# Load order, value stores and merge stores of a hybrid attention and recurrent encoder layer

**Trace summary.** The page is one execution under the profiler, slowest core; times in us unless marked ns, Lnnn a source line. Parts: engine busy times, 40 slices in busy tenths (PEclk is TensorE's granted clock), DMA queues, the critical chain, the costliest instruction groups (busy, mean ns, idle before and its releaser), DMA issues.

```text
span 2888.5 us, 49063 instructions
## 1 busy us (share of the span) xinstructions
PE 2737.6 (95%) x19010; PEld 1831.8 (63%) x19010; DVE 1622.5 (56%) x3112; ACT 1274.7 (44%) x2459; POOL 301.9 (10%) x264
## 2 busy tenths in 40 slices
PE   5889999999989989999997999999999999999997
PEld 1346666666658877545996666666666666666665
DVE  2875555464636655576686766666667765211112
ACT  2777465564636655112455544545444553100000
POOL 0000000000007669500222000000000000000000
PEclk8999999999999999999999999999999999999999
DMA  7531212122273444356543111111111136233311
GB/s 278 157 98 56 71 67 102 67 81 71 72 197 83 107 107 179 111 208 216 134 122 90 45 59 59 59 58 46 59 59 59 59 126 228 73 96 96 96 41 41
DMA packets 213571, 291.08 MB, mean 101 GB/s; under 512 B 58576, under 2 KB 163024, under 8 KB 208672
## 3 DMA queue, kind: packets, MB, share of 16 engines
q1 hardware_dynamic: 203488, 277.44, 30.3%
q10 hardware_dynamic: 8848, 8.74, 0.9%
q0 software_dynamic: 1072, 2.65, 0.2%
HBM read 201.96 MB, written 89.46 MB: 101 GB/s over the span
## 4 chain that ended last, share of the span: by engine, by line
PE 48%; DVE 5%; POOL 4%; DMA 2%; ACT 2%; issue 2%; ACTq 0%; SPq 0%; DVEq 0%; POOLq 0%
PE ps L2391 46%; POOL arena L888 2%; PE ps L2491 2%; DMA arena<-in_w_mod_rest 2%; DVE arena L2096 1%; ACT arena L1306 1%; POOL arena L880 1%; POOL arena L881 1%; DMA merged<-arena 1%; DVE arena L2086 1%; DVE arena L2070 0%; DVE arena L2062 0%; DVE arena L1995 0%; DVE arena L2082 0%; DVE arena L2072 0%
## 5 line engine op out<-in xcount | busy, mean ns | idle before, releaser
L2391 PE MATMUL ps<-arena 128*128 128x352 f16 (+1 forms) x15048 | 2095.8, 301 | 32.3 <-ACT arena L1052 10.9
L2391 PEld LDWEIGHTS ps<-arena 128*128 128x128 f16 x15048 | 1414.6, 97 | 714.6 <-issue 19.2
L2276 DVE SCALAR_TENSOR_TENSOR arena<-ps,arena 128x352 f32<-128x352 f32 (+1 forms) x64 | 29.9, 490 | 351.0 <-PE ps L2391 300.0
L1366 ACT ACTIVATE arena<-ps 128x352 f32<-128x352 f32 x264 | 119.6, 464 | 198.5 <-PE ps L2391 198.5
L1542 ACT ACTIVATE arena<-arena 128x352 f32<-128x352 f32 x48 | 23.9, 498 | 407.4 <-DVE arena L2276 407.4
L2491 PE MATMUL ps<-arena 128*128 128x424 f16 (+1 forms) x960 | 177.9, 348 | 7.3 <-DVE arena L1995 6.8
L2103 DVE SCALAR_TENSOR_TENSOR arena<-arena 128x512 f16<-128x512 f32 x154 | 103.7, 688 | 128.2 <-ACT arena L1330 128.2
L2477 PE MATMUL ps<-arena 128*128 128x64 f32 (+2 forms) x1200 | 152.4, 273 | 0.5 <-DVE arena L1959 0.5
L2491 PEld LDWEIGHTS ps<-arena 128*128 128x128 f16 x960 | 93.6, 98 | 91.0 <-DVE arena L1995 9.1
L2477 PEld LDWEIGHTS ps<-arena 128*128 128x128 f32 (+2 forms) x1200 | 146.7, 194 | 2.5 <-issue 0.6
L1034 ACT ACTIVATE arena<-ps 128x352 f32<-128x352 f32 x192 | 83.1, 462 | 141.0 <-PE ps L2391 140.8
(11 more groups left out here) (203 smaller groups left out, 2588.5 us busy)
## 6 DMA issues: line engine op xcount, KB each, us to landing
arena<-in_w_up SPq DMA_DIRECT2D x44, 512.0 KB, 3.9
ffn_hidden<-arena SPq DMA_DIRECT2D x44, 512.0 KB, 3.3
arena<-ffn_hidden SPq DMA_DIRECT2D x5, 3872.0 KB, 18.8
arena<-gates SPq DMA_DIRECT2D x8, 2112.0 KB, 9.7
arena<-in_w_proj SPq DMA_DIRECT2D x32, 512.0 KB, 4.4
gates<-arena SPq DMA_DIRECT2D x16, 1024.0 KB, 8.0
arena<-in_w_mod_rest SPq DMA_DIRECT2D x32, 512.0 KB, 3.7
arena<-in_w_down SPq DMA_DIRECT2D x7, 1408.0 KB, 6.0
```

The lines of the kernel that those rows point to most:

```text
L1366: act.activation(fcp[(0, 1, 2, 0)[i]][q], ps[:, bank_of((0, 2, 3, 4)[i], q), 0:CF], ACT.Copy, scale=CSF)\
L2391: mm = pe.matmul(out, wt[:, k, wp, :], act_t[:, k, hp], start=(first and k == 0 and n == 0), stop=(last and k == K - 1 and n == 2), skip_g ...
```

**Old kernel.**

- time, median of 3 runs: 2890.29 us (2881.82 to 2890.39)
- profiled execution: time, span: 2890.29 us, 2888.5 us
- PE busy: 2737.6 us (95%)
- VectorE busy: 1622.5 us (56%)
- ScalarE busy: 1274.7 us (44%)
- 0 to 35 us: PE busy, DMA traffic: 9.53 us, 364 GB/s
- 117 to 131 us (value stage): PE, DVE, ACT busy: 10.98, 12.47, 11.88 us
- 1196 to 1370 us (merge stage): PE, DVE, ACT busy: 163.34, 126.14, 36.42 us

**Reference program.**

```
shift, scale, gate = split(silu(c) @ mod_mix_w + b, 3)
h = rmsnorm(x, g) * (1 + scale) + shift
q, k, v, rx, rg, ga, gb = split(h @ w_in)
attn = chunk_band_attention(q, k, v)              # 8 heads of 64, a band of 8 chunks of 64 tokens
rnn  = rg_lru(conv4(rx)) * gelu(rg)
merged = sigmoid(ga) * (attn @ w_branch[:512]) + sigmoid(gb) * (rnn @ w_branch[512:])
x = x + gate * (merged @ w_out)
# then a gated ConvFFN over x with its own modulation, and a last rmsnorm
```

**Change tried.** The bias table gets a semaphore of its own, so that ScalarE waits for the parameters alone. At the start the first two token tiles and column groups are issued right after the first block of modulation weights; the value weights are issued after a wait for the third block. ScalarE makes the high part of the value weights after the fourth modulation row instead of before it. In the value stage SyncE issues the value stores of a group ahead of the next token tiles. In the merge stage the two semaphores of the stores become one, the store of a tile's first half, issued at the fourth block, moves behind the fifth with the others and is cut by halves of the prompt for both parts, and the first block of the next tile waits for all four stores.

```diff
--- before.py
+++ after.py
@@ -223,6 +223,7 @@
 
 
         par_loaded = sem("par_loaded")
+        tab_loaded = sem("tab_loaded")
         tab_ready = sem("tab_ready")
         bias_rows_stored = sem("bias_rows_stored")
         band_stored = sem("band_stored")
@@ -313,7 +314,7 @@
         d_step = sem("d_step")
         d_mhi = sem("d_mhi")
         d_mlo = sem("d_mlo")
-        m_stored = [sem(f"m_stored{i}") for i in range(2)]
+        m_stored = sem("m_stored")
         crow_loaded = sem("crow_loaded")
         crow_sig = sem("crow_sig")
         ada_step = sem("ada_step")
@@ -505,19 +506,19 @@
                              a["w_mod"][4 * g:4 * g + 4].rearrange("f p k m -> p f (k m)")).then_inc(mw_loaded[g], 16)
 
             sp.dma_start(par, a["params"]).then_inc(par_loaded, 16)
-            sp.dma_start(tab[0:8, :], a["rel_table"]).then_inc(par_loaded, 16)
+            sp.dma_start(tab[0:8, :], a["rel_table"]).then_inc(tab_loaded, 16)
             modulation_weights(0)
+            token_tile(0)
+            token_tile(1)
+            column_group(0)
+            column_group(1)
             modulation_weights(1)
             sp.wait_ge(mw_loaded[0], 16)
             modulation_weights(2)
-            token_tile(0)
-            token_tile(1)
             sp.wait_ge(mw_loaded[1], 16)
             modulation_weights(3)
+            sp.wait_ge(mw_loaded[2], 16)
             sp.dma_start(wv_raw, a["w_v"]).then_inc(wv_loaded, 16)
-            column_group(0)
-            column_group(1)
-            sp.wait_ge(mw_loaded[2], 16)
             token_tile(2)
             token_tile(3)
             column_group(2)
@@ -546,12 +547,12 @@
 
             n = 0
             for p in range(NP):
+                for _ in V_TILES[p - 1] if p else ():
+                    value_store(n)
+                    n += 1
                 for t in (2 * p + 5, 2 * p + 6):
                     if t < NTOK:
                         token_tile(t)
-                for _ in V_TILES[p - 1] if p else ():
-                    value_store(n)
-                    n += 1
                 if p and p + 2 <= NP:
                     sp.wait_ge(n_lo, N_COUNT[p - 1, 5])
                     sp.wait_ge(n_sum, 4 * p)
@@ -715,8 +716,7 @@
                     if m + 2 < KT:
                         out_tile(m + 2)
                 if f == KT - 1:
-                    sp.wait_ge(m_stored[0], 16 * (KT - 1))
-                    sp.wait_ge(m_stored[1], 48 * (KT - 1))
+                    sp.wait_ge(m_stored, 64 * (KT - 1))
                     merged_tile(mT01[0], 0, 0, KT - 1, mt_loaded[0])
                     sp.wait_ge(dm_used, 32)
                     merged_tile(mT01[1], 1, 0, KT - 1, mt_loaded[1])
@@ -724,8 +724,7 @@
             x_tile(0)
             x_tile(1)
             sp.wait_ge(e_split, KT)
-            sp.wait_ge(m_stored[0], 16 * KT)
-            sp.wait_ge(m_stored[1], 48 * KT)
+            sp.wait_ge(m_stored, 64 * KT)
             sp.wait_ge(mt_last, 2)
 
             for e in range(2 * NE):
@@ -913,7 +912,7 @@
 
         @block.scalar
         def _(act):
-            act.wait_ge(par_loaded, 32)
+            act.wait_ge(par_loaded, 16)
             act.activation(sgc, col("c", 0, 16), ACT.Sigmoid).then_inc(sp_a, 1)
 
             act.activation(small[:, 0:4], col("lam", 0, 4), ACT.Abs).then_inc(sp_a, 1)
@@ -971,11 +970,10 @@
             for t in range(2):
                 root0(t)
             for g in range(4):
-                if g == 3:
-                    act.wait_ge(wv_loaded, 16)
-                    act.activation(wv[:, 0], wv_raw, ACT.Copy, scale=WSF).then_inc(wv_hi, 1)
                 act.wait_ge(mod_filled, g + 1)
                 act.activation(arow[0:2, 512 * g:512 * g + 512], ps[0:2, 4 + g, :], ACT.Copy).then_inc(sp_a, 1)
+            act.wait_ge(wv_loaded, 16)
+            act.activation(wv[:, 0], wv_raw, ACT.Copy, scale=WSF).then_inc(wv_hi, 1)
             n = 0
             for p in range(NP):
                 modulate0(2 * p)
@@ -1240,13 +1238,12 @@
                 act.activation(mT01[e][:, KT - 1], mstage[:, :, t:t + CE], ACT.Copy).then_inc(mt_last, 1)
 
             def merge(f):
-                out = merged_d[:, f]
                 for n, (t, w) in enumerate(BLOCKS):
                     g, b = 5 * f + n, (5 * f + n) % 2
                     if n == 0 and f + 1 < KT:
                         merge_hi(f + 1)
-                    if n in (0, 2) and f:
-                        act.wait_ge(m_stored[n // 2], (16, 48)[n // 2] * f)
+                    if n == 0 and f:
+                        act.wait_ge(m_stored, 64 * f)
                     act.wait_ge(d_step, g + 1)
                     act.activation(mstage[:, 0, t:t + w], mrg[:, b, 0:w], ACT.Copy, scale=0.5 / WS).then_inc(d_mhi, 1)
                     if n >= 2:
@@ -1256,14 +1253,12 @@
                         last_tile_part(0, 0)
                     if f == KT - 1 and n == 3:
                         last_tile_part(1, 1024)
-                    if n == 3:
-                        act.wait_ge(d_mlo, 5 * f + 3)
-                        act.dma_start(out[:, :, 0, 0:1024], mstage[:, :, 0:1024]).then_inc(m_stored[0], 16)
                 act.wait_ge(d_mlo, 5 * f + 5)
-                act.dma_start(out[:, :, 1, 0:1024], mstage[:, :, 1024:TP]).then_inc(m_stored[1], 16)
+                out = merged_d[:, f]
                 for h in range(2):
+                    act.dma_start(out[:, :, h, 0:1024], mstage[:, :, 1024 * h:1024 * h + 1024]).then_inc(m_stored, 16)
                     act.dma_start(out[:, :, h, 1024:TH], mstage[:, :, TP + 32 * h:TP + 32 * h + 32])\
-                        .then_inc(m_stored[1], 16)
+                        .then_inc(m_stored, 16)
 
 
             for g in range(NU + 3):
@@ -1554,7 +1549,7 @@
                 ins.then_inc(dve_seq, 1)
                 dve.wait_ge(dve_seq, done[0])
 
-            dve.wait_ge(par_loaded, 32)
+            dve.wait_ge(tab_loaded, 16)
 
             dve.tensor_scalar(tabr[0:8, 0:383], tab[0:8, 0:1].to_broadcast([8, 383]), -1.0, None, ALU.mult)\
                 .then_inc(tab_ready, 1)
@@ -2076,8 +2071,7 @@
             def normed(e):
                 p, h = e // 2, e % 2
                 if e == 0:
-                    dve.wait_ge(m_stored[0], 16 * KT)
-                    dve.wait_ge(m_stored[1], 48 * KT)
+                    dve.wait_ge(m_stored, 64 * KT)
                 dve.wait_ge(norm_std, e + 1)
                 dve.reciprocal(erstd, estd).then_inc(norm_rs, 1)
                 if p:
```

**Estimate beforehand.** Bounds: PE's modulation chain at the start, ScalarE and VectorE together in the value stage, store landings mostly hidden by PE's lead in the merge. -12.5 + 15 + 3.5 = +6 us, put a little lower at 2895 us; 8 in 10 between 2883 and 2905.

**After the run.** New time over old: 1.0146, so slower.

The changed kernel takes 2930.01 us (median of 4 runs, 2924.7 to 2934.14) against 2889.14 us before (median of 4 as well): 1.0146 times as long, 95% interval 1.0121 to 1.017. The forecast was 2895 us with a range to 2905.

A forecast was written before the change was run, and what follows sets the result against it.

The forecast's parts named there:

- The merge stage, forecast at 3.5 us: Merge stage: first block waits for all stores, mostly hidden; 0.3 us for each of seven tiles plus 1.5 us, 3.5 us lost.
- The landing was put at 6.8 us: Merge stage: a tile's first block waits for all stores to land, 6.8 us in the median row.
- three blocks ahead: Merge stage: PE runs up to three blocks ahead, so most of the wait for the stores is hidden.
- The value stage, forecast at 15 us: Value stage: VectorE waits about 3 us for a late token tile, second to sixth group, 5 x 3 = 15 us lost.
- The start, forecast at 12.5 us gained: Start: second modulation product about 14 us earlier, value-weight copy sticking out by about 1.5 us; net 12.5 us gained.
- the landing of the second weight block: Start: by bytes at 364 GB/s the second block of modulation weights lands near 22 us.
- the rest follows: Start: once the second modulation product starts about 14 us earlier, everything behind it in the chain comes earlier too.
- The 1.5 us of the value-weight copy: Start: the 3.60 us copy, hidden before, stands after the last modulation row and sticks out by about 1.5 us.
- the summed forecast of +6 us: Whole kernel: start, value stage and merge stage sum to -12.5 + 15 + 3.5 = +6 us.
- the strongest counter case: Whole kernel: value stalls only 1 us each, merge hidden: -12.5 + 5 = -7.5 us, 2883 us; faster by over 0.3%: chance 0.12.

**Why the prediction was wrong.**

The main cause of the measured loss is the merge stage. There the first block of a tile came to wait for stores that are issued at the end of the tile before, behind loads for a later tile, and the block is written some 10 us after the last of these issues, where it was 1 us before. The offset to the kernel before grows by 27.7 us in this stage out of 37.9, and with this part of the change alone the kernel takes 2917.95 us against 2888.11 (1.0101 times, 1.008 to 1.0121).

**The merge stage, forecast at 3.5 us: the direction was right, the size wrong by a factor of eight.** This is the step that failed. The landing was put at 6.8 us, the median over all transfers of `merged`; that median mixed early stores with late ones and with the loads that read `merged` back. The trace before had the number for the late place: its 16 KB stores, issued there, took 9.3 us (median). At the boundary looked at, what the first block waits for stands behind about 3.6 MB of weights, gates and modulation rows, and the block was written 9.9 us after the last issue. Then PE was said to run three blocks ahead, so that most of the wait would be hidden. The trace before spoke against it: PE waited there already, five times and 6.8 us in total, for the VectorE step that frees its banks, so at these places it had no free bank left and a later VectorE step delays it at once. VectorE works in order: it stood 6.46 us before the low part of the first block, and only then came its other work and the step for the third block. The next tile took 26.6 us from store to store, against 22.3 at the same boundary before. Over the stage PE's wait on that step went from 6.8 to 27.3 us, which is 20.5 of the 27.7 us; 5.2 more are PE busy for longer on the same products, at a granted clock of 0.94 against 0.97, and 1.6 the wait ahead of the first output product.

**Which half of that part costs.** Both, the moved wait more. With the early store kept and only the wait moved to the first block the kernel took 2904.01 us (1.0052 times, 1.0035 to 1.0069), and its merge stage was 16.8 us longer in the trace; with both waits kept and only the early store moved to the end it took 2901.26 us (1.0043 times, 1.0026 to 1.0059), and the stage was 6.1 us longer; with both moves, 24.4 us longer. By the times the halves look alike, but half of the late store's excess lies in its trace in projections and attention, which that edit does not touch, and stays unexplained. In either, the first block waits for a store issued some 3 us behind the loads for a later tile and is written about 9 us after it. That the loads in flight make the landing long is read from the traces (3.0 us median for the large stores where half go out early, 9.5 us where all go late; in the changed kernel 11.2 us from the last issue to the first block behind 4.2 MB of loads, 2.9 us behind 0.5 MB); it was not tried by itself.

**The value stage, forecast at 15 us: right in mechanism and nearly in size.** The forecast said that VectorE would wait some 3 us for a late token tile in each of five groups. The second token tile of a group is issued after the value stores; VectorE waits for it in five groups, 16.5 us in total, and the stage is 16.9 us longer. With this order alone the kernel took 2907.29 us (1.0062 times, 1.0046 to 1.0079), 18 us more by the ratio.

**The start, forecast at 12.5 us gained: wrong, it is 5.2 us in the profiled execution and nothing that can be measured by itself.** With the start part alone the kernel took 2886.34 us against 2887.14 (0.9993 times, 0.9984 to 1.0003). Its first value product began at 68.9 us, the changed kernel's at 65.2, and those of the five traces with the old start at 68.6 to 71.1. The forecast said that with the first token tile ahead of the second weight block PE's second modulation product would begin 14 us earlier, and that all behind it would follow. The first step of it was right: the first token tile no longer holds PE back, and VectorE's squares of it ran at 11.25 us, not 30.55. The failing step is the landing of the second weight block, put near 22 us by dividing bytes by a mean rate. Its product began at 28.5 us in the changed kernel and at 33.2 us with the start part alone, each time right after the block; from 26 us on the traffic was 215 and 213 GB/s at a DMA share of 0.52 and 0.51. And "the rest follows" was wrong too: when the columns were moved behind it, the block landed by 21.9 us, but the third came only at 38.8 us, and the first value product moved by 1.7 us. In these traces a better place for one weight block moved the wait to another; why the third came so late was not tried. The 1.5 us of the value-weight copy were right: the wait ahead of the first value product grew from 9.73 to 11.14 us.

**The sum.** The excesses of the three parts alone (-0.07%, +0.62%, +1.01%) give 1.56%; the whole change measured 1.46%. So the parts nearly add up. Against the summed forecast of +6 us the trace has 31.9 us more: 24.2 in the merge stage, 7.3 at the start, 1.9 in the value stage and -1.6 elsewhere. The range ended at 2905 us because the term that came out largest stood in the sum at 3.5 us. The side that was named as the strongest counter case, a faster kernel, was the wrong one to worry about.

**What to carry to other kernels.**

- Before a wait is called hidden by an engine's lead, look whether that engine already waits on the same line in the trace before. A few microseconds there mean that at times no free buffer is left, and a new delay upstream can go through: here 6.8 us became 27.3.
- A buffer that is written again at once wants its store early and its wait late: half of the buffer stored while the other half is made, and a wait only for the half that is written next. Here the joined wait made the stage 16.8 us longer, the late store 6.1 us, both together 24.4 us.
- Take the landing time of a transfer from transfers in the same place, with the same loads in flight, not from a median over all; and where several blocks of weights are waited for in turn, look at the arrival of each: putting one first moved the wait to the next.

**What the runs showed of the hardware.**

- A store of 16 KB in 64-byte pieces took as long to land as one of 512 KB issued with it: 9.8 against 9.4 us in the changed kernel.
- With the start part alone the DMA traffic of the core was 388 GB/s at full share until 26 us, then 213 GB/s at a share of 0.51 until the second weight block had landed at 33.2 us. Why half of the share was idle was not looked into.
- PE's first 144 projection products took 21.64 us in the three traces where it had waited 1.66 us just ahead of them, at a granted clock of 1.00 in the 25 us from their start. In the five traces where it had waited 3.3 us they took 22.92 to 24.46 us at a granted clock of 0.95 to 0.88, so part of them ran at the lower level of 1.2 GHz. Three of these five kernels have the value stage of the kernel before, so the later token tiles are not the reason for this, or not for all of it.
